# The first block's output projection starts with two tiles, piece by piece over four merged chunks

**Profiler page.** The page is one execution under the profiler, slowest core; times in us unless marked ns, Lnnn a source line. Parts: engine busy times, 40 slices in busy tenths (PEclk is TensorE's granted clock), DMA queues, the critical chain, the costliest instruction groups (busy, mean ns, idle before and its releaser), DMA issues.

```text
span 3650.6 us, 71165 instructions
## 1 busy us (share of the span) xinstructions
PE 3512.9 (96%) x27438; PEld 3364.2 (92%) x27438; DVE 2520.5 (69%) x4246; ACT 1736.8 (48%) x3177; POOL 116.6 (3%) x209
## 2 busy tenths in 40 slices
PE   6899999899999999999999999999998999999998
PEld 6898888898899999999999999888966899999998
DVE  7886535888658787878787888643366577677554
ACT  4531112546855454444545445642255565555444
POOL 0001000000200000000000000000000000000000
PEclk9999999999999999999999999999999999999999
DMA  9979875744666767777777777432211455555554
GB/s 401 404 270 367 336 280 197 262 173 152 220 254 252 294 252 296 266 285 268 272 281 268 286 270 267 172 127 93 93 47 37 149 204 190 193 195 192 176 195 152
DMA packets 118205, 829.55 MB, mean 227 GB/s; under 512 B 13104, under 2 KB 13232, under 8 KB 26800
## 3 DMA queue, kind: packets, MB, share of 16 engines
q1 hardware_dynamic: 88416, 619.20, 46.9%
q0 software_dynamic: 29520, 206.58, 15.0%
HBM read 806.86 MB, written 16.78 MB: 226 GB/s over the span
## 4 chain that ended last, share of the span: by engine, by line
PE 88%; DVE 6%; ACT 2%; DMA 2%; issue 1%; POOL 0%; DVEq 0%; SPq 0%; ACTq 0%
PE ps L1142 23%; PE ps L1143 23%; PE ps L1144 23%; PE ps L1117 9%; DVE arena L1677 2%; PE ps L1204 1%; PE ps L1206 1%; PE ps L1207 1%; ACT arena L597 1%; PE ps L1175 1%; DVE ring_low L1660 1%; DMA gates_scratch<-arena 1%; PE ps L1515 1%; DMA gates_scratch<-cb 0%; PE ps L1131 0%
## 5 line engine op out<-in xcount | busy, mean ns | idle before, releaser
L597 ACT ACTIVATE w_parts<-ring 128x512 fp32r<-128x512 f32 x1288 | 792.5, 631 | 942.6 <-PE ps L1144 689.9
L1660 DVE TENSOR_TENSOR ring_low<-ring,w_parts 128x512 fp32r<-128x512 f32 x1288 | 835.9, 688 | 418.8 <-ACT w_parts L597 399.4
L1144 PE MATMUL ps<-x_high,ring_low 128*128 128x256 f32 (+1 forms) x3936 | 1111.4, 282 | 0.0
L1142 PE MATMUL ps<-x_high,w_parts 128*128 128x256 f32 (+1 forms) x2528 | 723.7, 286 | 28.9 <-DMA arena<-in_keys 9.4
L1144 PEld LDWEIGHTS ps<-x_high,ring_low 128*128 128x128 f32 x3936 | 742.6, 189 | 7.7
L1143 PE MATMUL ps<-x_low,w_parts 128*128 128x256 f32 (+1 forms) x2528 | 721.4, 285 | 0.0
L1142 PEld LDWEIGHTS ps<-x_high,w_parts 128*128 128x128 f32 x2528 | 477.9, 189 | 38.3 <-DMA arena<-in_keys 9.8
L1660 DVE TENSOR_TENSOR ring_low<-ring,w_parts_ff 128x512 fp32r<-128x512 f32 (+1 forms) x544 | 357.3, 675 | 208.3 <-ACT w_parts_ff L597 201.7
L1142 PE MATMUL ps<-at_high,w_parts 128*128 128x256 f32 x1792 | 497.2, 277 | 0.0
L1144 PE MATMUL ps<-at_high,ring_low 128*128 128x256 f32 x1792 | 494.8, 276 | 0.0
L1143 PE MATMUL ps<-at_low,w_parts 128*128 128x256 f32 x1792 | 494.7, 276 | 0.0
(11 more groups left out here) (261 smaller groups left out, 6185.0 us busy)
## 6 DMA issues: line engine op xcount, KB each, us to landing
ada<-in_ada POOLq DMA_DIRECT2D x144, 1024.0 KB, 7.1
ring<-in_peer_down SPq DMA_DIRECT2D x128, 1024.0 KB, 5.0
ring<-in_peer_up SPq DMA_DIRECT2D x128, 1024.0 KB, 6.4
ring<-in_w_in SPq DMA_DIRECT2D x102, 1024.0 KB, 6.8
ring<-in_w_up SPq DMA_DIRECT2D x88, 1024.0 KB, 4.9
ring<-in_w_down SPq DMA_DIRECT2D x64, 704.0 KB, 4.1
arena<-in_ada SPq DMA_DIRECT2D x32, 1024.0 KB, 8.3
arena<-in_ada POOLq DMA_DIRECT2D x16, 1024.0 KB, 8.4
```

The source lines that it names most:

```text
L597: return nc.scalar.activation(*a, **k)
L1142: mm(to, w_high, high(k), start=(k == 0), stop=False)
L1144: ins = mm(to, w_low, high(k), start=False, stop=(k == k_all - 1))
L1660: vv.tensor_tensor(ring_low[:, slot, cols], ring[:, slot, cols], parts[:, m, 0:w].bitcast(F32), ALU.subtract).then_inc(lo_ready, 1)
```

**Starting point.**

| | before |
|---|---|
| median of 3 runs | 3652.36 us |
| profiled execution: its own time | 3652.29 us |
| its span | 3650.6 us |
| TensorE matmul busy | 3512.9 us (96%) |
| VectorE busy | 2520.5 us (69%) |
| ScalarE busy | 1736.8 us (48%) |
| chain that ended last | PE 88%, DVE 6%, ACT 2%, DMA 2% |
| mean granted clock of TensorE | 0.987 |

**Reference program.**

```python
gate_a = jax.nn.sigmoid(proj[..., off + POOL_WIDTH:off + POOL_WIDTH + D])
gate_b = jax.nn.sigmoid(proj[..., off + POOL_WIDTH + D:])
...
merged = gate_a * (attn @ w_attn_branch[layer]) + gate_b * (pool @ w_pool_branch[layer])
h = h + gate1 * (merged @ w_out[layer])

xn2 = rms_norm(h, norm2_g[layer]) * (1.0 + scale2) + shift2
h = h + gate2 * peer_ffn(xn2, peer_wq[layer], peer_keys[layer], peer_down[layer], peer_up[layer])
```

**Patch.** TensorE's wait for all merges is gone, and the first two tiles of the projection go through `split_pair`, which the next projection used already: for each group of four chunks it waits for that group's low part, then adds that group's piece of both tiles. ScalarE makes the high part of merged chunks as each merge is done, and the high parts of the weights of tiles 0 and 1 between the third merge and the fourth. VectorE makes each low part behind the evictions of the branch tile that follows its merge, the last one at the end, and the remainders of tile 0 ahead of the evictions of branch tile 6, those of tile 1 ahead of those of branch tile 7. `gain_of` moves ahead of the branch tiles.

```diff
 ScalarE
+            merged_high(0)
+            merged_high(1)
             act.wait_ge(c2_in, 32)
             act_fn(cb[:, 0, :], cb[:, 0, :], ACT.Silu).then_inc(c_silu, 1)
             act_fn(cb[:, 1, :], cb[:, 1, :], ACT.Silu).then_inc(c_silu, 1)
-            for b in range(4):
-                act.wait_ge(merged, b + 1)
-                act_fn(GH[:, 4 * b:4 * b + 4, :], ga[:, 4 * b:4 * b + 4, :], ACT.Copy).then_inc(xh_ready, 1)
-            for n in range(KC + 3):
+            merged_high(2)
+            for n in range(2):
+                tile_in("wo", 0, 0, n)
+                high(WO, "wo", 0, 0, n, n, fresh=True)
+            merged_high(3)
+            for n in range(2, KC + 3):
 TensorE
-            def split_summed(name, parts, high, low, run):
-                for u in range(16):
+            def split_summed(name, parts, high, low, run, first=0):
+                for u in range(first, 16):
...
-            pe.wait_ge(merged, 4)
-            pe.wait_ge(xl_ready, 4 + 4)
-            split_summed("wo", WO, GH, GL, "b1")
+            split_pair("wo", 0, 0, WO, [ps[:, (OUTS["wo"] + t) % BANKS, 0:T] for t in range(2)],
+                       lambda k: GH[:, k, :], lambda k: GL[:, k, :], 4)
+            split_summed("wo", WO, GH, GL, "b1", 2)
 VectorE
+            gain_of(mod1[:, 64:80], vc("norm2_g"))
+            def merged_low(b):
+                c = slice(4 * b, 4 * b + 4)
+                dve.wait_ge(xh_ready, 4 + b + 1)
+                vv.tensor_tensor(GL[:, c, :], ga[:, c, :], GH[:, c, :].bitcast(F32), ALU.subtract).then_inc(xl_ready, 1)
             for t in range(8):
                 g = ga if t % 2 == 0 else gb
+                if t >= 6:
+                    low(WO, SPLIT["wo"] + PIECES * (t - 6) + 1, t - 6, t - 6)
                 for n in range(4):
...
+                if t >= 2 and t % 2 == 0:
+                    merged_low(t // 2 - 1)
+            merged_low(3)
-            gain_of(mod1[:, 64:80], vc("norm2_g"))
-            lows(ga, GH, GL, 4)
...
             for n in range(17):
-                for t in ((0, 1) if n == 0 else (n + 1,)):
-                    low(WO if t < 16 else WP, SPLIT["wo"] + PIECES * t + 1, t, t % RING)
                 if n:
+                    low(WO if n < 15 else WP, SPLIT["wo"] + PIECES * (n + 1) + 1, n + 1, (n + 1) % RING)
```

More of the change, by code:

```diff
@@ L754, in _, with merged_high @@
                         .then_inc(o_copied, 1)
+            def merged_high(b):
+                act.wait_ge(merged, b + 1)
+                act_fn(GH[:, 4 * b:4 * b + 4, :], ga[:, 4 * b:4 * b + 4, :], ACT.Copy).then_inc(xh_ready, 1)
+            merged_high(0)
+            merged_high(1)
             act.wait_ge(c2_in, 32)
@@ L1661, in low @@
                                      ALU.subtract).then_inc(lo_ready, 1)
[L1663 to L1668, removed]
             dve.wait_ge(c_silu, 1)
```

**Effect.** Run time stayed within half a per cent, down by 0.24%.

| | before | after |
|---|---|---|
| median | 3656.48 us (20 runs, 3651.82 to 3660.51) | 3647.20 us (20 runs, 3643.97 to 3652.62) |
| ratio | | 0.9976, 95% interval 0.9970 to 0.9982 |
| profiled execution, its span | 3652.29, 3650.6 us | 3644.26, 3642.5 us |
| TensorE matmul busy | 3512.9 us | 3506.5 us |
| mean granted clock | 0.987 | 0.990 |

The kernel is faster by 9.3 us between the medians, 8.8 us by the ratio. Single executions of either kernel differ by up to 9 us, as much as the effect, so the traces, one execution of each kernel, are compared over one stretch: from the first matmul of the branch tiles to the first matmul of the query projection.

A forecast was written before the change was run, and what follows sets the result against it. The prediction took the projection as bound by TensorE (40.00 of 40 us). Idle 7.2 plus clock 1.5 gave 8.7 us, less a few tenths: 3652.4 - 8.4 = 3644.0 us, range 3641.5 to 3649.0.

The forecast's parts named there:

- The idle term: Between the last branch matmul and the output projection: TensorE's gap of 7.2 us should vanish whole.
- The clock term: At the projection's start: the slow clock, 1.95 us at 0.50 and 4 us at 0.88, vanishes, saving about 1.5 us.
- the last chunks come in time: At the projection's start: last low part ready at about 602, last chunks wanted only near 606.3, after six pieces of 8.4 us.
- a later stage would not take the gain back: After the restart: projection bound by TensorE (40.00 of 40), VectorE at 35 of 40, so the shift should last to the end.
- the transfer of the keys shifts with the projection's end: Behind the projection: the keys' transfer starts when the projection ends, so it moves earlier with it; no separate size given.
- The way it could have been slower: Branch tiles: evictions behind remainders awaiting weights' transfer stop TensorE twice for 4 us with clock loss: 3656 us; slower 0.05.
- rougher order on VectorE: VectorE, with the work moved earlier: a few tenths of a us taken off the 8.7 us gain.
- The most likely outcome: Whole kernel: faster by over 0.2%, chance 0.62, against 0.33 within 0.2% and 0.05 slower.

**Why the prediction was right.**

**The main cause.** TensorE stood still for 7.2 us between the last branch matmul and the first matmul of the output projection, waiting for the last eviction, the last merge, a small product (0.18 us), four low parts and the first weight remainder, all on VectorE, and then ran 2.9 us at half clock. The change does all but the last merge's share of that work beside the branch tiles, and lets the projection start on chunks that are ready. The 8.8 us are 7.2 of idle time, 1.4 of low clock, and 0.2 lost at the restart, which also stayed where the wait was filled with unused matmuls. The stretch from the first branch matmul to the query projection fell from 168.35 to 159.53 us, 8.8 us; the medians fell from 3656.48 to 3647.20 us, ratio 0.9976 (0.9970 to 0.9982).

**The idle term** (7.2 us gone whole) held: TensorE had no idle time left there, 5.00 of 5 us busy from 598 and 4.00 of 4 from 603. It took both parts of the change. With the start by blocks alone undone a wait of 4.12 us was left and the stretch took 165.24 us, 3.1 less than before. With the high parts and remainders of the weights alone made late the wait was 4.81 us and the stretch 167.39 us, 1.0 less than before. In the second the wait is shorter by 2.4 us, but a longer stretch at low clock, 5.3 us against 2.9, took 1.2 of that back, and a later start of VectorE at the stretch's end 0.3. The two gains sum to 4.1 of the 8.8 us: TensorE can start only when the later of its inputs is ready, so that one part undone spoils most of what the other brings. No run has the start by blocks with the low parts of the merged chunks late, so these two are not told apart.

**The clock term** (1.5 us, read from windows at 0.50 and 0.88) held: with the wait of the kernel before filled by 16 matmuls that nobody uses, the granted clock stayed at 1.00 and the stretch took 166.97 us, 1.4 us less; in the kernel without the start by blocks nine such matmuls gave 1.4 us too (165.24 to 163.87). The Trainium skill, "TensorE: Matmul & The Clock Gate", in its table of terms, puts the penalty at the throttled time multiplied by the share of the clock that is gated; half of 2.9 us is 1.45, an estimate by that rule, and these traces agree with their 1.4.

**That the last chunks come in time** (ready near 602, wanted near 606.3, a margin of 4.3 us) held: 604.55 against about 608.7 in a trace that began the branch 2.6 us later, a margin of 4.1 us.

**That a later stage would not take the gain back** held. From 640 to 680 us TensorE stayed busy all the time (40.00 of 40 us), with VectorE at 35.94. From the projection's last matmul to the query projection's first it took 11.11 us before (699.55 to 710.66) and 11.12 us after (693.36 to 704.48). The prediction gave as a reason that the transfer of the keys shifts with the projection's end. It did, but it is not what TensorE waited for. The chain there and VectorE's low part of the kernel before, then the same of the kernel after:

```profile
699.84 10.16 DMA arena<-in_keys
710.00 0.66 issue
710.66 0.55 PE ps L1142
709.34 1.23 DVE L1630 TENSOR_TENSOR x_low<-ada,x_high 128x1024 fp32r<-128x1024 f32 x1 [2.10 <-ACT x_high L597]
```

```profile
693.64 7.08 DMA arena<-in_keys
700.72 3.76 issue
704.48 0.55 PE ps L1151
703.15 1.23 DVE L1639 TENSOR_TENSOR x_low<-ada,x_high 128x1024 fp32r<-128x1024 f32 x1 [2.10 <-ACT x_high L597]
```

The transfer took 3.1 us less, yet the wait changed by 0.01 us: in both TensorE resumes 0.1 us behind the end of the low part (710.57 and 704.38). A transfer named in the chain, then, need not be the thing to shorten.

**The way it could have been slower** (evictions behind remainders that wait for the weights' transfer) did not come about, but by little. ScalarE waited 0.27 us for the transfer of tile 1. VectorE waited 1.65 us for the first high part of tile 0, which stood on ScalarE behind the high part of the third merge (588.40, 1.06 us) and not behind a transfer. The accumulator that branch tile 7 needs was free about 0.65 us before TensorE wanted it.

**The numbers.** The few tenths taken off for rougher order on VectorE did not appear: 8.7 us forecast ahead of them, 8.8 measured in the stretch. The time came out 3.2 us above the forecast of 3644.0. The forecast started from a median of three runs, 3652.4, while twenty runs of the same kernel gave 3656.5; that the time stayed inside the range rests on the range's width, not on a better base. Few runs are not the whole reason for that shift: in the later comparison nineteen runs of the same kernel had a median of 3652.37 us again, and what moves it is open. The gain, 8.4 us forecast against 9.3 by medians and 8.8 by the ratio, was nearer than the time. The most likely outcome, faster by over 0.2% at 0.62, came with a ratio 0.24% below 1, but the interval reaches from 0.18% to 0.30%, so it is not clear of 0.2%.

**What to carry to other kernels.**

At the seam of two stages, list what truly must follow the last instruction of the first (here one eviction, merge, high part and low part, 4.1 us) and give the bound engine that much work that doesn't need it; moving preparation ahead alone stops at that floor, and starting by blocks stops at whatever preparation was left (4.8 us with only the weights' parts late). Add the clock to the price of an idle time of several us. When an effect is as large as the spread of single executions, measure the stretch in the traces, and forecast the gain rather than the time: the median of the kernel before was 3656.5 us in one comparison and 3652.4 in another.

**What the runs showed of the hardware.**

- The same kind of idle time left low-clock stretches of different length behind it: 2.9 us after 7.2 us of idle (the kernel before), 2.9 us after 4.1 us, but 5.3 us after 4.8 us. In all three the clock had fallen to 0.50 (1.2 GHz) before TensorE restarted, and split matmuls started every 0.213 us against 0.113 at 2.4 GHz. The Trainium skill, "TensorE: Matmul & The Clock Gate", section on the clock gate, says that the number of slow matmuls at a kernel's start varies from run to run of one kernel. Here about 13 were slow after the wait of 4.1 us and 24 after that of 4.8 us, but these are restarts in mid-kernel, one trace of each of two kernels; no run here shows how one of them varies.
- TensorE restarting at full clock behind an idle time of 0.2 to 0.3 us still lost two tenths: from the first projection matmul to the projection's end it took 93.12 and 93.13 us with filled waits, and 92.89 us from the branch's end (600.47) where the projection follows it directly. There the record of the first projection matmul begins at 600.12 already, beside the last branch matmul, so the two tenths look like this lost overlap; no run tests that.
